# Inverse levels: the product with I - V in place of a product and a subtraction, and the evacuations shared out anew

## What was changed

At levels 1 to 4 `levw` used to be copied as V (`wx`) by ScalarE, and `levy` was subtracted from the old `yx` by VectorE. Now VectorE makes I - V at every level (as it did at level 5), so that the second product is the new Y and X itself, and `levy` is a copy: for head group 0 by VectorE, for head group 1 by ScalarE. At level 5, where ScalarE copied both head groups, the same sharing holds. TensorE's instructions are as before.

```diff
 # ScalarE
-                elif kind == "levw":
-                    if 0 < a[2] < LEVELS - 1:
-                        free(copy(wx[:, unit_no(a[0], a[1])].rearrange("p h c -> p (h c)"), filled(f)[:, 0:HB * CHUNK]), f)
                 elif kind == "levy":
-                    if a[2] == LEVELS - 1:
-                        free(copy(yx[:, unit_no(a[0], a[1]), 0].rearrange("p h c -> p (h c)"), filled(f)[:, 0:HB * CHUNK]), f)
+                    if a[1] == 1:
+                        n = HB * CHUNK * (2 if a[2] < LEVELS - 1 else 1)
+                        act.wait_ge(d_free[f_level(*a[:2], a[2] - 1) % D_N], f_level(*a[:2], a[2] - 1) // D_N + 1)
+                        free(copy(yx[:, unit_no(a[0], a[1])].rearrange("p a h c -> p (a h c)")[:, 0:n], filled(f)[:, 0:n]), f)
 # VectorE
                         free(v.tensor_tensor(yx[:, b].rearrange("p a h c -> p (a h) c"), eye, heads(filled(f)[:, :]), ALU.subtract), f)
-                    elif l == LEVELS - 1:
+                    else:
 
                         free(v.tensor_tensor(wx[:, b], eye, heads(filled(f)[:, 0:HB * CHUNK]), ALU.subtract), f)
                 elif kind == "levy":
                     s, hb, l = a
                     b = unit_no(s, hb)
-                    if l < LEVELS - 1:
-                        y = yx[:, b].rearrange("p a h c -> p (a h c)")
+                    if hb == 0:
+                        n = HB * CHUNK * (2 if l < LEVELS - 1 else 1)
+                        y = yx[:, b].rearrange("p a h c -> p (a h c)")[:, 0:n]
                         evacuated(f_level(s, hb, l - 1))
-                        free(v.tensor_tensor(y, y, filled(f)[:, :], ALU.subtract), f)
+                        free(v.tensor_copy(y, filled(f)[:, 0:n]), f)
```

## The computation

```python
def gated_delta_rule(q, k, v, g, beta):
    ...
    gc = jnp.cumsum(g, axis=-1)
    decay = jnp.exp(jnp.where(lower, gc[..., :, None] - gc[..., None, :], -jnp.inf))
    kb = k * beta[..., None]
    L = jnp.where(strict, jnp.einsum('bhncd,bhnmd->bhncm', kb, k) * decay, 0.0)
    A = L + jnp.eye(C, dtype=f32)
    rhs = jnp.concatenate([v * beta[..., None], kb * jnp.exp(gc)[..., None]], axis=-1)
    sol = lax.linalg.triangular_solve(A, rhs, left_side=True, lower=True, unit_diagonal=True)
    ...
```

## The kernel as it stood

| | |
|---|---|
| time, median of 3 runs | 554.22 us (549.51 to 569.73) |
| the profiled execution | 549.17 us; span of its slowest core (core 3) 547.4 us |
| spans of the 8 cores | 536.9 to 547.4 us |
| TensorE matmul busy | 464.5 us, 85% |
| VectorE busy | 327.3 us, 60% |
| ScalarE busy | 244.9 us, 45% |
| GpSimd busy | 142.6 us, 26% |
| chain that ended last | TensorE 67%, VectorE 13%, ScalarE 7%, issue 7%, DMA 3% |

### Profiler output for the unedited kernel

How to read it: one execution, slowest core, us unless ns; L and a number is a source line. 1 busy time by engine, 2 the same in 40 slices (tenths; PEclk the granted TensorE clock), 3 DMA queues, 4 the chain that set the end, 5 groups by cost and what they waited for, 6 DMA issues and landing times.

```text
span 547.4 us, 14357 instructions; the slowest of 8 cores (536.9 to 547.4 us)
## 1 busy us (share of the span) xinstructions
PE 464.5 (85%) x6056; PEld 324.0 (59%) x6056; DVE 327.3 (60%) x639; ACT 244.9 (45%) x448; POOL 142.6 (26%) x194
## 2 busy tenths in 40 slices
PE   1559967838999879989987997899999599999996
PEld 1458966836768756767754675667675134455531
DVE  2950659292464575778366757676786426898520
ACT  4710687244552253252543623544432415998420
POOL 0230001125447049059486036011201000000000
PEclk9778998776898888999989998989999799999999
DMA  8940221010351033222431311275969579999993
GB/s 220 335 172 1 79 78 38 9 70 1 117 194 41 2 117 118 79 79 79 131 116 41 118 41 65 90 272 156 296 226 328 157 264 311 323 325 339 337 316 125
DMA packets 23732, 84.96 MB, mean 155 GB/s; under 512 B 2649, under 2 KB 3569, under 8 KB 23541
## 3 DMA queue, kind: packets, MB, share of 16 engines
q1 hardware_dynamic: 23669, 84.05, 46.9%
HBM read 83.50 MB, written 0.27 MB: 153 GB/s over the span
## 4 chain that ended last, share of the span: by engine, by line
PE 67%; DVE 13%; issue 7%; ACT 7%; DMA 3%; POOL 1%; SPq 0%; DVEq 0%; ACTq 0%; POOLq 0%
PE g_bank L905 19%; PE g_bank L867 7%; PE g_bank L883 5%; PE g_bank L830 4%; PE g_bank L894 3%; DVE dnc L1656 3%; PE d_bank L820 3%; PE d_bank L997 2%; PE d_bank L967 2%; ACT w_hi L1334 2%; DVE w_lo L1593 2%; PE d_bank L1015 2%; PE g_bank L889 2%; PE d_bank L1010 2%; PE d_bank L813 2%
## 5 line engine op out<-in xcount | busy, mean ns | idle before, releaser
L1593 DVE TENSOR_TENSOR w_lo<-raw,w_hi 128x1024 fp32r<-128x1024 f32 x52 | 66.9, 1289 | 57.0 <-ACT w_hi L1334 57.0
L1334 ACT CAST w_hi<-raw 128x1024 fp32r<-128x1024 f32 x52 | 54.2, 1046 | 35.7 <-PE g_bank L905 22.0
L2119 POOL TENSOR_TENSOR nm<-nn,cst 128x256 f32<-128x256 f32 x72 | 55.0, 764 | 57.8 <-PE d_bank L969 39.6
L1656 DVE SCALAR_TENSOR_TENSOR dnc<-g_bank,par,dnc 128x270 f32<-128x270 f32 x64 | 28.9, 493 | 42.2 <-ACT dnc L1380 41.4
L1894 DVE TENSOR_TENSOR yx<-yx,d_bank 128x512 f32<-128x512 f32 x48 | 30.7, 679 | 10.5 <-PE d_bank L1010 10.4
L883 PE MATMUL g_bank<-hT_hi,w_hi 128*128 128x274 f32 x128 | 29.9, 318 | 5.9 <-DVE dnc L1656 4.5
L883 PE MATMUL g_bank<-hT_lo,w_hi 128*128 128x274 f32 x128 | 29.1, 312 | 0.0
L967 PEld LDWEIGHTS d_bank<-yx,nm 64*64 64x64 f32 x480 | 17.6, 142 | 19.4 <-issue 15.6
L883 PE MATMUL g_bank<-hT_hi,w_lo 128*128 128x274 f32 x128 | 29.0, 311 | 0.0
L967 PE MATMUL d_bank<-yx,nm 64*64 64x64 f32 x480 | 21.7, 233 | 8.4 <-issue 4.6
L905 PE MATMUL g_bank<-w_hi,hown_hi 128*66 128x512 f32 (+1 forms) x62 | 28.5, 460 | 0.0
(11 more groups left out here) (410 smaller groups left out, 1237.7 us busy)
## 6 DMA issues: line engine op xcount, KB each, us to landing
raw<-in_stream SPq DMA_DIRECT2D x77, 512.0 KB, 4.0
raw_more<-in_stream SPq DMA_DIRECT2D x27, 512.0 KB, 6.8
raw_late<-in_stream SPq DMA_DIRECT2D x25, 512.0 KB, 7.0
raw_chain<-in_stream SPq DMA_DIRECT2D x15, 512.0 KB, 6.3
xt<-in_xs SPq DMA_DIRECT2D x5, 512.0 KB, 9.9
cst<-in_consts SPq DMA_DIRECT2D x1, 1648.5 KB, 18.2
mx<-in_mem SPq DMA_DIRECT2D x1, 1024.0 KB, 7.3
bias<-bias_rows SPq DMA_DIRECT2D x1, 664.1 KB
```

The source lines that it names most:

```text
L1334: copy(hi_of(u), raw_of(u)).then_inc(hi_made, 1)
L1593: v.tensor_tensor(lo_of(u), raw_of(u), hi_of(u).bitcast(F), ALU.subtract).then_inc(lo_made, 1)
L1656: ins = v.scalar_tensor_tensor(y, g_filled(fg + b)[:, j:j + n], param("conv", j * 12 + (c + 4) % 12), y, ALU.mult, ALU.add)
L2119: say(g_.tensor_tensor(nm[:, b, l % 2], nn[:, b], four(pair_mask(l)), ALU.mult), nm_made)
```

## Measured

The kernel now needs 0.51% more time.

The changed kernel takes 552.18 us in the median; over the same runs the kernel before took 549.87 us. The ratio is 1.0051 (95% interval 1.0036 to 1.0065): slower by half a per cent, 2.8 us. (The ratio compares only launches in which no die was in its slower state, while the medians are over all twenty of each kernel, so their difference is 2.3 us.) The granted clock does not account for it: in the profiled launches its mean over the eight cores is 0.934 before and 0.936 after.

The account below looks back on a forecast made before the run. TensorE was taken to set the pace in the inverse levels, busy 53.7 and 53.5 of 60 us. 554.2 - 2 (shared copies) + 1 (late I - V) gave 553 us, 8 times in 10 between 545 and 561 us.

Parts of the forecast that it names:

- the copies of Y and X side by side: End of each inverse level: two 512-wide copies on two engines halve a 1.36 us serial tail in three places, 2 us less.
- late evacuations of the first product: Before the second product: I - V waits on VectorE, the fuller queue, behind 1.3 us weight splits in some levels; 1 us allowed.
- the strongest way to a slower end: In the levels: 20 of 24 wait 0.7 us for I - V behind other VectorE work, adding 14 us: 568 us.
- The copy costs what the subtraction did: Evacuation of Y and X: a 512-wide copy was expected to take about 680 ns, like the 679 ns subtraction on VectorE.
- The added work: Level evacuations: VectorE gains 3.5 us over 24 levels, 6 us in all with the last level; ScalarE loses about as much.

## Looking back

### Why the prediction was wrong

The forecast was 553 us from 554.2, a shade faster, as the sum of two terms: 2 us less for the copies of Y and X side by side, 1 us more for late evacuations of the first product. Measured were 552.2 us from 549.9, slower by 2.8 us (2.0 to 3.6 by the interval). Both mechanisms were right in kind; the size of the second was not, and with it the sign. That 553 lies within 1 us of the measured time is luck: the base of 554.2 us, a median of three launches, was 4 us above the median of twenty.

1. **The main cause, and the step that failed: the evacuation of the first product went into the fuller queue, and for what it would cost there the prediction allowed 1 us; it is 4.8 us.** With the evacuation of V moved from ScalarE to VectorE and nothing else changed, the kernel became 0.87% slower (0.55 to 1.19%), 4.8 us of 550. In the changed kernel TensorE's idle time in front of the second product is 7.1 us in twelve places, where it was 1.2 us in two. The place in the queue does most of it, not the added work: with 18 weight splits put behind I - V instead of ahead of it, the work of VectorE being the same, the wait for I - V fell from 6.7 to 1.6 us and the kernel from 552.2 to 545.9 us, 6.5 us by the ratios. In the kernel before, the same reordering gave 2 us, so some 4.5 us of that are the cost of I - V standing behind splits (good to about 1.6 us; by fixed marks in one trace of each kernel it is 2.6 us).

2. **Where that step could have been caught.** The prediction took the busy shares, 44 of 60 us for VectorE against 20 for ScalarE, and guessed that few levels would be late. But lateness is set by what stands directly ahead in the queue. The profile before had it: ScalarE idled 25.9 us before its 48 copies of V, so it was there in time, and VectorE idled 57.0 us before weight splits, blocked in front of ScalarE's casts:

```profile
L1593 DVE TENSOR_TENSOR w_lo<-raw,w_hi 128x1024 fp32r<-128x1024 f32 x52 | 66.9, 1289 | 57.0 <-ACT w_hi L1334 57.0
```

   Work put behind such a split inherits the split's wait, the 1.2 to 1.4 us of the split itself, and then takes its own 0.74 us for two head groups. The forecast named this as the strongest way to a slower end, but gave it all or nothing: 20 of 24 levels at 0.7 us, or next to none. It was eleven waits, 6.7 us in all, and five of them, two at the beginning of the levels and three at their end, make 5.0 us of that.

3. **The gain of side by side copies was there, at about the size that was said.** The forecast was 2 us. With the copies of Y and X shared and V left to ScalarE (a kernel that leaves out the subtraction from I at levels 1 to 4, so that only its time counts), it took 547.2 us against 550.0, 0.49% or 2.7 us less (1.4 to 3.9). Of that, 1.6 us are seen as a shorter wait of TensorE for Y before the next level's first product, 5.9 us before and 4.3 us here; with V moved alone and Y still subtracted by VectorE it is 4.3 us too, and in the changed kernel 2.8. So the runs show what the sharing is worth, but not wait by wait where it is gained.

4. **The copy costs what the subtraction did: right.** 686 against 679 ns on VectorE, 584 ns on ScalarE. Sparing the addition spares no time on the engine; what the identity buys is that the step needs no old Y and is a plain copy, so that ScalarE can take half of it.

5. **The added work was right for VectorE and too large for ScalarE.** VectorE's busy time rose by the 6 us that were forecast (327.3 to 333.3 us). ScalarE was to lose about as much, and its busy time fell by 2.4 us (244.9 to 242.5). The copies of V that it gave up ran in pairs that overlap, 15.5 us busy for 48 of 376 ns, and the wide copies of Y that it took do not, 14.0 us for 24 of 584 ns. This did not decide the outcome.

6. **ScalarE, which now waits for the second product before its copies, is not the cause.** It idled 59.9 us in front of its copies of Y, which looks alarming in the table, but with both copies given to VectorE the kernel took 555.2 us, no faster than the changed kernel's 552.2. Its casts of weights did not come later either: VectorE idled 57.0 us for them before the change and 54.9 us after.

Together, +4.8 and -2.7 us give +2.1 us, against +2.8 us measured; the intervals leave 1 to 2 us open in each. With the splits behind I - V in both versions the change has its sign turned: ratio 0.9932 for the changed kernel and 0.9963 for the kernel before, each against the unaltered kernel before, so the change would then be worth about 0.3%. That is the difference of two comparisons made apart, each uncertain by 0.18%, so it is likely but not shown beyond doubt.

### What to carry to other kernels

Where TensorE waits for an evacuation before its next product, do not choose the engine by its busy share but by what stands directly ahead of that place in its queue: idle time before the evacuation, ended by TensorE, means that the engine is in time (25.9 us before 48 copies of V on ScalarE); next to none means that it is often late (3.7 us before 60 evacuations on VectorE, with 6.7 us of waits of TensorE behind them). When an evacuation on the critical path is moved to another engine, move what does not hurry and may block (here splits that wait for another engine) behind it in the same step. An algebraic form that spares an addition is worth something here only because it lets a second engine take half of the evacuation: with VectorE doing all of it, both forms took the same time (555.2 and 555.0 us).

### What the runs showed that was not expected

Putting 18 of VectorE's splits up to a few places later gained 0.37% in the kernel before as well, where VectorE has almost nothing of the first product to evacuate. Splitting later had no cost that showed: no wait of TensorE's products for `w_lo` came up at the projections of that stretch. Why 2 us were had there stays open; in the traces part of it goes with the granted clock, 0.97 before and 0.98 to 1.00 with the splits later in the last stretch of the levels.

The granted clock also hid a part of what the longer waits cost. With V moved to VectorE alone it was 0.99 on all eight cores from the first to the last product of mn, where six of the eight had 0.96 before; that stretch took 127.2 us against 130.0, although little was gained there in waits (for Y 4.4 us against 5.9 on core 2, and 1.7 us of new ones for V). Why the clock was higher is not shown. A sum of waits is therefore not yet the change of the time.
